# A gather stage reordered: all u tiles, then all v tiles, and a last v tile in two halves

**Profile.** The page is one execution under the profiler, slowest core; times in us unless marked ns, Lnnn a source line. Parts: engine busy times, 40 slices in busy tenths (PEclk is TensorE's granted clock), DMA queues, the critical chain, the costliest instruction groups (busy, mean ns, idle before and its releaser), DMA issues.

```text
span 439.7 us, 3528 instructions; the slowest of 8 cores (437.1 to 439.7 us)
## 1 busy us (share of the span) xinstructions
PE 260.4 (59%) x1442; PEld 96.7 (22%) x1442; DVE 138.1 (31%) x259; ACT 51.2 (12%) x134; POOL 61.3 (14%) x69
## 2 busy tenths in 40 slices
PE   3999999999797999564942325332333233322332
PEld 1344444444254553131410100000000000000000
DVE  4523000000733200210530598244333443334324
ACT  2531000000413300000100021000000000000001
POOL 1000000000000000000056116523232323310000
PEclk9999999999989659776675558555555555555555
DMA  8999999999999999999999999999999999999980
GB/s 236 331 339 344 344 341 333 350 327 339 328 338 335 347 344 338 335 341 332 331 339 339 339 343 345 337 340 315 335 335 343 339 341 344 345 320 334 347 291 30
DMA packets 20400, 143.48 MB, mean 326 GB/s; under 512 B 2284, under 2 KB 2668, under 8 KB 4240
## 3 DMA queue, kind: packets, MB, share of 16 engines
q1 hardware_dynamic: 10832, 75.77, 51.2%
q0 software_dynamic: 9216, 67.11, 44.8%
q10 hardware_dynamic: 336, 0.37, 0.3%
HBM read 142.99 MB, written 0.26 MB: 326 GB/s over the span
## 4 chain that ended last, share of the span: by engine, by line
DMA 44%; PE 38%; DVE 9%; another core or an unknown queue 5%; issue 1%; ACT 1%; DVEq 0%; ACTq 0%
DMA ring<-in_peer_u,rows 25%; DMA ring<-in_peer_v,rows 10%; DMA ring<-in_w_pq 8%; PE psum L379 7%; PE psum L387 7%; PE psum L346 3%; PE psum L369 3%; PE psum L546 3%; DVE ring L1058 2%; PE psum L560 2%; PE psum L656 2%; PE psum L404 2%; PE psum L430 1%; DMA square<-in_rows 1%
## 5 line engine op out<-in xcount | busy, mean ns | idle before, releaser
L656 PE MATMUL psum<-ring,hT 128*32 128x512 f32 x256 | 59.3, 1016 | 126.0 <-DMA ring<-in_peer_v,rows 90.0
L1058 DVE SCALAR_TENSOR_TENSOR ring<-ring,psum 128x2048 f32<-128x2048 f32 x32 | 72.8, 2286 | 100.6 <-DMA ring<-in_peer_u,rows 98.8
L323 POOL DMA_INDIRECT ring<-in_peer_u,rows x32 | 30.1, 939 | 262.0 <-DVE rows L1040 217.5
L656 PEld LDWEIGHTS psum<-ring,hT 128*32 128x32 f32 x256 | 7.0, 137 | 178.2 <-ACT hT L777 162.5
L323 POOL DMA_INDIRECT ring<-in_peer_v,rows x32 | 29.9, 934 | 60.2 <-DVE ring L1058 54.8
L613 PE MATMUL psum<-ring,qpT 128*32 128x256 f32 x256 | 22.9, 502 | 20.3 <-DMA ring<-in_w_pq 15.2
L387 PE MATMUL psum<-ring,hT 128*128 128x512 f32 x64 | 34.9, 626 | 0.0
L379 PE MATMUL psum<-ring,hT 128*64 128x512 f32 x128 | 31.2, 632 | 0.0
L773 ACT ACTIVATE acted<-dot 128x1 f32<-128x1 f32 x32 | 6.5, 203 | 158.6 <-DVE ring L1058 155.3
L913 DVE COPY qp<-psum 128x512 f32<-128x512 f32 x1 | 0.7, 690 | 71.2 <-PE psum L404 71.2
L346 PE MATMUL psum<-square,ckv 36*128 36x512 f32 (+1 forms) x18 | 15.3, 1044 | 7.0 <-DMA square<-in_rows 7.0
(11 more groups left out here) (189 smaller groups left out, 232.5 us busy)
## 6 DMA issues: line engine op xcount, KB each, us to landing
ring<-in_w_ch SPq DMA_DIRECT2D x16, 1024.0 KB, 20.4
ring<-in_w_wo SPq DMA_DIRECT2D x16, 1024.0 KB, 26.6
ring<-in_w_pq SPq DMA_DIRECT2D x16, 1024.0 KB, 33.1
ring<-in_w_b SPq DMA_DIRECT2D x8, 1024.0 KB, 17.9
ring<-in_w_kvq SPq DMA_DIRECT2D x8, 960.0 KB, 19.1
ring<-in_w_uq SPq DMA_DIRECT2D x3, 768.0 KB, 14.3
ring<-in_x_all SPq DMA_DIRECT2D x2, 1024.0 KB, 8.5
ring<-in_w_uk SPq DMA_DIRECT2D x2, 1024.0 KB, 12.3
```

The lines of the kernel that those rows point to most:

```text
L323: pool.indirect_dma_start(ring[:, n % RING, :], None, table[:, :], bass.IndirectOffsetOnAxis(ap=rows[:, g:g + 1], axis=0)).then_inc(gather ...
L656: last = mm(ps[0][rows_of(j), :], mixing[:, g, :], slot("v", g)[:, j * W:(j + 1) * W], start=False, stop=g == TILES - 1)
L1058: nc.vector.scalar_tensor_tensor(out=slot("u", g), in0=slot("u", g), scalar=1.0, in1=h1_rows, op0=ALU.mult, op1=ALU.mult, accum_out=dot[:, ...
```

**Old kernel.**

| | before |
|---|---|
| time, median of 3 runs | 441.77 us (441.25 to 442.56) |
| profiled execution | 441.51 us |
| its span, slowest of 8 cores | 439.7 us (437.1 to 439.7) |
| PE busy | 260.4 us (59%) |
| DVE busy | 138.1 us (31%) |
| ACT busy | 51.2 us (12%) |
| POOL busy | 61.3 us (14%) |
| moved by DMA | 143.48 MB, mean 326 GB/s |
| mean granted TensorE clock of the slowest core | 0.714 |

**Reference program.**

```python
D_MODEL, PEER_HEADS, PEER_TOPK, PEER_BLOCK = 2048, 8, 16, 128
...
        idx = i1 * N_KEYS + i2                       # (token, head, 16) rows of the expert tables
        g = jax.nn.softmax(best_s, axis=-1)
        u = expert_u[idx]
        a = jax.nn.gelu(jnp.einsum('thkd,td->thk', u, xb).astype(jnp.float32), approximate=False)
        w = (g * a).astype(xb.dtype)
        return jnp.einsum('thk,thkd->td', w, expert_v[idx])
...
        f = peer_ffn(...)
        h = layer_norm(DEEPNORM_ALPHA * h + f, ln2_g[layer], ln2_b[layer])
    return h[:, N_META:]
```

**Change tried.** It touches the order of the gathers, the last v tile, and the norm at the end.

- All 32 u tiles come ahead of all 32 v tiles in `STREAM`.
- The v table's columns are laid out on the host so that the first half of a row holds the first 256 columns of each of the four row blocks. TensorE adds the two halves up in two PSUM banks, with twice the matmuls at half the width.
- The last v tile is gathered as two pieces of half a row, with row numbers of their own (`last_rows`) and a semaphore for the first. The statistics of the first half are taken after the first piece's matmuls, those of the second half after the last matmul. Six statistics more for each row block go through the fold.
- `block_norm` takes the width of the statistics and, at the end, a source that lies in two banks. `h1`'s norm computes as it did.

```diff
@@ -129,7 +130,7 @@
           + [("uq", k) for k in range(QT)] + [("b", k) for k in range(KT // 2)] + [("uk", k) for k in range(2)]
           + [("uv", k) for k in range(2)] + [("wo", k) for k in range(KT)] + [("pq", k) for k in range(KT)])
 N_LOADS = len(STREAM)
-STREAM += [(kind, g) for g in range(TILES) for kind in ("u", "v")]
+STREAM += [("u", g) for g in range(TILES)] + [("v", g) for g in range(TILES)]
 PLACE = {item: n for n, item in enumerate(STREAM)}
...
@@ -314,15 +316,22 @@
                                   ident[0:ROW_PARTS, 0:ROW_PARTS].unsqueeze(2).to_broadcast([ROW_PARTS, ROW_PARTS, T])
                                   ).then_inc(blocks_made, 1)
 
-            for g in range(TILES):
-                if g % TOPK == 0:
+            half_rows = peer_v.rearrange("e (h n) -> (e h) n", h=2)
+            for kind, g in STREAM[N_LOADS:]:
+                if kind == "u" and g % TOPK == 0:
                     pool.wait_ge(rows_ready, g // TOPK + 1)
-                for kind, table in (("u", peer_u), ("v", peer_v)):
-                    n = PLACE[kind, g]
-                    wait_slot_free(pool, n)
+                n, table = PLACE[kind, g], peer_u if kind == "u" else peer_v
+                wait_slot_free(pool, n)
+                if (kind, g) != ("v", TILES - 1):
                     pool.indirect_dma_start(ring[:, n % RING, :], None, table[:, :],
                                             bass.IndirectOffsetOnAxis(ap=rows[:, g:g + 1], axis=0)
                                             ).then_inc(gathered[n % RING], 16)
+                else:
+
+                    for h in range(2):
+                        pool.indirect_dma_start(ring[:, n % RING, h * D // 2:(h + 1) * D // 2], None, half_rows,
+                                                bass.IndirectOffsetOnAxis(ap=last_rows[:, h:h + 1], axis=0)
+                                                ).then_inc(gathered[n % RING] if h else first_half_landed, 16)
 
         @block.tensor
         def _(pe):
...
@@ -648,16 +657,33 @@
             score_keys(1)
 
 
-            mm(ps[0][:, :], ident, h1_alpha, start=True, stop=False)
-            for g in range(TILES):
+            for h in range(2):
+                mm(ps[h][:, 0:HALF_W], ident, h1_alpha[:, h * HALF_W:(h + 1) * HALF_W], start=True, stop=False)
+            def v_part(g):
+                return slot("v", g).rearrange("p (h j n) -> p j h n", h=2, j=J)
+
+            for g in range(TILES - 1):
                 pe.wait_ge(mixing_ready, g + 1)
                 wait_landed(pe, "v", g)
-                for j in range(J):
-                    last = mm(ps[0][rows_of(j), :], mixing[:, g, :], slot("v", g)[:, j * W:(j + 1) * W],
-                              start=False, stop=g == TILES - 1)
+                for h in range(2):
+                    for j in range(J):
+                        last = mm(ps[h][rows_of(j), 0:HALF_W], mixing[:, g, :], v_part(g)[:, j, h],
+                                  start=False, stop=False)
                 last.then_inc(used["v"], 1)
 
-            fold_stats(3, 2)
+
+            g = TILES - 1
+            pe.wait_ge(mixing_ready, g + 1)
+            pe.wait_ge(first_half_landed, 16)
+            for j in range(J):
+                last = mm(ps[0][rows_of(j), 0:HALF_W], mixing[:, g, :], v_part(g)[:, j, 0], start=False, stop=True)
+            last.then_inc(first_half_done, 1)
+            wait_landed(pe, "v", g)
+            for j in range(J):
+                last = mm(ps[1][rows_of(j), 0:HALF_W], mixing[:, g, :], v_part(g)[:, j, 1], start=False, stop=True)
+            last.then_inc(used["v"], 1)
+
+            fold_stats(3, 2, J * 2 * BN)
 
...
@@ -805,19 +831,22 @@
 
 
 
-            def block_stats(src):
-                link(nc.vector.bn_stats(own_stats[:, :], src))
+            def spread_own(width):
                 mask = EARLY.cut(early, "block_mask")
-                shape = [P, J, BN]
-                nc.vector.tensor_tensor(spread_stats[:, :, :], own_stats[:, :].unsqueeze(1).to_broadcast(shape),
+                shape = [P, J, width]
+                nc.vector.tensor_tensor(spread_stats[:, 0:J * width].rearrange("p (j s) -> p j s", j=J),
+                                        own_stats[:, 0:width].unsqueeze(1).to_broadcast(shape),
                                         mask.unsqueeze(2).to_broadcast(shape), ALU.mult).then_inc(stats_spread, 1)
 
-            def block_norm(o, src, g, b, bank, count, done, pieces=1):
+            def block_norm(o, src, g, b, bank, count, done, width, pieces=1):
                 dve.wait_ge(stats_folded, count)
-                nc.vector.bn_aggr(mv[:, 3, :], ps[bank][:, 0:J * BN]).then_inc(var_ready, 1)
+                nc.vector.bn_aggr(mv[:, 3, :], ps[bank][:, 0:J * width]).then_inc(var_ready, 1)
                 dve.wait_ge(var_ready, 3 + count)
                 cuts = [slice(n * W // pieces, (n + 1) * W // pieces) for n in range(pieces)]
-                step(nc.vector.scalar_tensor_tensor(out=resid, in0=src, scalar=mv[:, 3, 0:1], in1=g,
+                centred, gain = resid, g
+                if pieces > 1:
+                    centred, gain = (a.rearrange("p (h n) -> p h n", h=pieces) for a in (resid, g))
+                step(nc.vector.scalar_tensor_tensor(out=centred, in0=src, scalar=mv[:, 3, 0:1], in1=gain,
                                                     op0=ALU.subtract, op1=ALU.mult))
                 rooted_next()
                 link(nc.vector.reciprocal(rstd[:, :], std[:, 3:4]))
...
@@ -985,8 +1014,9 @@
 
 
             dve.wait_ge(used["wo"], KT)
-            block_stats(ps[1][:, :])
-            block_norm(h1, ps[1][:, :], ROWS.cut(rows_sb, "ln1_g"), ROWS.cut(rows_sb, "ln1_b"), 3, 1, h1_ready)
+            link(nc.vector.bn_stats(own_stats[:, 0:BN], ps[1][:, :]))
+            spread_own(BN)
+            block_norm(h1, ps[1][:, :], ROWS.cut(rows_sb, "ln1_g"), ROWS.cut(rows_sb, "ln1_b"), 3, 1, h1_ready, BN)
             dve.wait_ge(h1_ready, 1)
...
@@ -1037,6 +1067,11 @@
                 link(nc.vector.tensor_reduce(key[:, :, :], hot[:, :, :, :], AX.X, ALU.add))
                 link(nc.vector.scalar_tensor_tensor(out=row_f[:, :], in0=key[:, 0, :], scalar=float(N_KEYS),
                                                     in1=key[:, 1, :], op0=ALU.mult, op1=ALU.add))
+                if batch == BATCHES - 1:
+                    for h in range(2):
+                        step(nc.vector.tensor_scalar(last_rows[:, h:h + 1], row_f[:, TOPK - 1:TOPK], 2.0, float(h),
+                                                     ALU.mult, ALU.add))
+                    settle()
                 nc.vector.tensor_copy(rows[:, batch * TOPK:(batch + 1) * TOPK], row_f[:, :]).then_inc(rows_ready, 1)
 
 
...
@@ -1060,10 +1095,13 @@
                                                ).then_inc(used["u"], 1)
 
 
+            dve.wait_ge(first_half_done, 1)
+            step(nc.vector.bn_stats(own_stats[:, 0:BN], ps[0][:, 0:HALF_W]))
             dve.wait_ge(used["v"], TILES)
-            block_stats(ps[0][:, :])
-            block_norm(resid, ps[0][:, :], ROWS.cut(rows_sb, "ln2_g"), ROWS.cut(rows_sb, "ln2_b"), 3, 2, out_ready,
-                       pieces=2)
+            link(nc.vector.bn_stats(own_stats[:, BN:2 * BN], ps[1][:, 0:HALF_W]))
+            spread_own(2 * BN)
+            block_norm(resid, psum[:, 0:2 * 512].rearrange("p (h n) -> p h n", h=2)[:, :, 0:HALF_W],
+                       ROWS.cut(rows_sb, "ln2_g"), ROWS.cut(rows_sb, "ln2_b"), 3, 2, out_ready, 2 * BN, pieces=2)
 
 
 def kernel(**inputs):
...
@@ -1107,7 +1145,8 @@
         "ln1_g": a["ln1_g"][0], "ln1_b": a["ln1_b"][0], "ln2_g": a["ln2_g"][0], "ln2_b": a["ln2_b"][0],
     }
     shared = {f"w_{n}": np.ascontiguousarray(w) for n, w in weights.items()}
-    shared.update(peer_u=np.ascontiguousarray(a["peer_u"][0]), peer_v=np.ascontiguousarray(a["peer_v"][0]))
+    halves_first = a["peer_v"][0].reshape(-1, J, 2, HALF_W).transpose(0, 2, 1, 3).reshape(-1, D)
+    shared.update(peer_u=np.ascontiguousarray(a["peer_u"][0]), peer_v=np.ascontiguousarray(halves_first))
     positions = np.concatenate([a["meta_tokens"], a["x"][0]], axis=0)
     maps = []
     for core in range(CORES):
```

More of the change, by code:

```diff
@@ L64 @@
 BN = 6
+HALF_W = W // 2
 class Columns:
@@ L151, in build @@
         own_h = sb("own_h", [P, W])
-        stats, own_stats = sb("stats", [P, 3, J * BN]), sb("own_stats", [P, BN])
-        spread_stats = sb("spread_stats", [P, J, BN])
+        stats, own_stats = sb("stats", [P, 3, J * BN]), sb("own_stats", [P, 2 * BN])
+        spread_stats = sb("spread_stats", [P, J * 2 * BN])
         mv = sb("mv", [P, 4, 2])
@@ L179, in build @@
         key = sb("key", [P, 2, TOPK])
-        row_f, rows = sb("row_f", [P, TOPK]), sb("rows", [P, TILES], U32)
+        row_f, rows, last_rows = sb("row_f", [P, TOPK]), sb("rows", [P, TILES], U32), sb("last_rows", [P, 2], U32)
         gate, gsum = sb("gate", [P, TOPK]), sb("gsum", [P, 4])
@@ L254, in build @@
```

(9 more changed lines are left out.)

**After the run.** Run time stayed within half a per cent, down by 0.27%.

| | before | after |
|---|---|---|
| median of 13 runs each | 441.71 us (441.01 to 443.2) | 440.57 us (439.95 to 441.31) |
| ratio | 1 | 0.9973, 95% interval 0.9963 to 0.9983 |
| profiled execution | 441.51 us | 440.07 us |
| its span, slowest core | 439.7 us (core 3) | 438.3 us (core 6) |
| PE, DVE busy | 260.4, 138.1 us | 264.7, 137.4 us |

The kernel is faster by 1.14 us (0.75 to 1.63 by the interval). The prediction was 438.0 us, with a range of 436.3 to 440.2. Every ratio in this document leaves out the few executions in which one die was clearly slower, at a lower granted clock.

The account below looks back on a forecast made before the run. Loads were taken to bound the kernel: 441.8 - 4.2 (2.9 dot product and ScalarE, 1.0 matmuls, 0.3 statistics) + 0.4 (0.2 wider fold, 0.2 shorter gathers and later landing) = 438.0 us, range 436.3 to 440.2.

Parts of the forecast that it names:

- the 2.9 us for the dot product: Before the last matmuls: with v last, the dot product and both ScalarE steps are done long before, removing 2.9 us.
- Half of the matmuls off the end: Behind the last landing: half of the eight matmul passes' 1.98 us is left, about 1.0, removing 1.0 us.
- Shorter statistics less the wider fold: At the end: 256-column statistics, about 0.4 instead of 0.71, remove 0.3 us; wider fold, aggregation and two-bank read return 0.2.
- The same bytes at the same pace: In the gathers: order does not change the bytes, about 3.1 us a tile, so the last byte stays at 428.83.
- the path by which the kernel would have become slower: Gathers of one kind slow the loads to 3.2 us per tile, costing 6.4, about 444 us; chance of slower 0.04.

**Why the prediction was wrong about the size.**

**The main cause.** The step that failed is the 2.9 us for the dot product. The prediction took the last v tile to be there with the last u tile, at 428.8 us, or "too by 430". From 428.85 on it booked the whole way to the last matmuls, the dot product and two ScalarE steps, 2.9 us, as a gain. In fact the last v tile landed 2.4 to 2.7 us after the last u tile (on one core 429.1 against 426.4 us), and only 0.2 to 0.6 us before its matmuls began, on the four cores whose landings the trace has. A load ran beside the chain that was shown, and ended nearly as late; taking the dot product away was worth 0.27 us. Two runs show it. With the last dot product and its ScalarE steps left out of the old kernel, the time fell by 0.5 us (ratio 0.9989, interval 0.9963 to 1.0016), which may be nothing and is not 2.9, and the time from the last landing to the end fell from 8.36 to 8.09. With only the last two gathers exchanged, so that u landed last, the same work cost 2.3 us more (1.0053, interval 1.0019 to 1.0087). With 0.27 in place of 2.9 the prediction's own sum gives 441.8 - 0.27 - 1.0 - 0.3 + 0.4 = 440.6 us; 440.57 was measured. That it fits so closely is luck, as the sum below shows.

**Where the misreading came from.** The bytes that moved after 430 us on the slowest core, 0.29 MB, were put down to the output of 0.26 MB. The 0.03 MB left looked like nothing. It was one DMA engine of sixteen: at a share of 0.06 and 25 GB/s it was at work on the gathers until 430.97 us. The last few tens of kilobytes, on one engine, date the landing: on core 6, where both are in the trace, the gathers' last packet ended at 428.80 us and the tile landed at 429.12. The Trainium skill's page "DMA: Bandwidth & Descriptors", section "Why a DMA increments its semaphore by 16 and not by 1", says that the engines that share a transfer finish independently and that the semaphore counts them. The trace agrees: on core 3 of the kernel before, the DMA share falls from 0.83 at 425 us through 0.37 and 0.14 to 0.06.

**Half of the matmuls off the end, forecast at 1.0 us: right.** From the last landing to the last statistics it is 2.19 us in the old kernel without its last dot product, and 1.10 us in the changed one, on average over cores 4 to 7. That saves 1.1. Some 0.2 of it is the granted clock, which rose at the end on three of these cores; on the fourth, where it stayed at 0.50, the way is 1.30 us, 0.9 less. The gain depends on the order: with the halves alone and the gathers in turn, no change of the time could be told (ratio 1.0007).

**Shorter statistics less the wider fold, forecast at 0.3 - 0.2 us: right at the old clock.** The statistics at the end take 0.44 instead of 0.71 us, the aggregation 0.39 instead of 0.28. From the start of these statistics to the end of the span it is 5.60 us on average over the 8 cores, against 5.90. On the two cores whose clock stayed at 0.50 it is 5.79, which is the 0.1 that was forecast. The other 0.2 is the clock: where it has risen, TensorE's part of the fold takes 0.44 us instead of 0.64.

**The same bytes at the same pace: right.** The DMA share is 0.99 in both stages, at 339 and 337 GB/s, so neither the u stage nor the v stage ran dry, and the path by which the kernel would have become slower was not taken.

**The sum.** The time from the last landing to the end fell from 8.36 to 6.70 us on cores 4 to 7: 0.27 for the dot product, about 1.1 for the matmuls and 0.3 for the statistics, 1.7 in all. Some 0.4 of that is the risen clock, which the prediction did not count on. The median fell by 1.14, about 0.5 less, with an uncertainty as large. So two things that the prediction lacked, the clock and these 0.5 us, nearly cancel.

In the two profiled executions the last landing was later by 1.5 us on cores 4 to 7 (430.7 against 429.2). But there the first gather was issued 1.4 us later already (224.1 against 222.6 us on average), where both kernels do the same work, and from it to the last landing it was 206.6 us in both. So this pair of traces doesn't show that the change moved the landing. The runs hint at where the 0.5 us lie: averaged over the cores, the two other kernels that kept the two banks, one with the last tile in one gather and one with the gathers in turn, were also some 0.5 us slower than the time behind their last landing says, and those with one bank were not. What these kernels have in common is the two banks with twice the matmuls at half the width, the new order of v's columns and the row numbers for the halves. No run takes one of these away by itself, and why they would cost 0.5 us stays open.

**What to carry to other kernels.**

Before the time between a landing and the next step is booked as a gain, look up when the other operand of that step landed, even if no wait names it. A chain of waits shows the operand that came last, and says nothing of one that came 0.3 us earlier. When loads bound a kernel to its end, as here, the work that counts is what lies behind the very last landing. It helps to put the operand with the least work behind it last, and then to cut that tile. By the times from the last landing to the end, the cut of the last tile gained 0.7 us here (7.41 to 6.70) and the removed dot product 0.3; the kernel's own time doesn't tell the cut from nothing, since the new order alone had the same ratio as the whole change, 0.9973. A DMA share of one sixteenth near the end can be a transfer that has not landed.

**What the hardware showed that had not been expected.**

- The DMA engines run dry over some 5 us, not together. On core 3 of the kernel before, the share is 0.83 in the stretch from 425 to 426 us and 0.06 from 430 to 431.
- The granted clock of TensorE rose at the very end, around the last tile, on six of the eight cores of the changed kernel, and on none of the old one. On one core (core 2) it was up earlier too, 0.67 on average from 360 to 380 us. In the changed kernel TensorE was busy for 6.65 of 10 us from 420 to 430 us on its slowest core, against 3.26 in the old one, at 0.50 (1.2 GHz) in both; then the changed kernel's clock was 0.67 on average from 430 us on, on the way to the upper level (2.4 GHz), where the old one stayed at 0.50. With the new order alone, the last eight matmul passes took 1.58 us at a rising clock on one core, and 1.98 us in the old kernel at 0.50.
